# Table loads moved behind the Fourier loads, first weight cast and second x group released one adaLN block earlier, one scale moved behind the first eviction

**Profile.** One profiled execution on the slowest core, in us unless ns is written; L12 is line 12 of the kernel. 1 busy time (PEld: TensorE's weight loads), 2 busy tenths in 40 slices (PEclk: granted clock), 3 DMA queues, 4 the chain that ended last, 5 costly groups with the idle time before them and its releaser, 6 DMA issues.

```text
span 1262.8 us, 19703 instructions; the slowest of 8 cores (1249.7 to 1262.8 us)
## 1 busy us (share of the span) xinstructions
PE 1203.5 (95%) x6128; PEld 564.2 (45%) x6128; DVE 700.2 (55%) x1133; ACT 474.9 (38%) x818; POOL 318.8 (25%) x406
## 2 busy tenths in 40 slices
PE   5799689999999999998999999999998999999997
PEld 0254344444444455545444444444443444444443
DVE  0384285554857668857556355445554663564544
ACT  1384232233323458845423432334232333332322
POOL 0131022461131232201721311312225413122111
PEclk9899899999999999999999999999999999999999
DMA  8999696325465278844430331413326315124121
GB/s 272 257 256 149 169 156 145 100 84 167 138 178 195 75 239 270 272 148 128 97 110 24 109 110 62 138 42 96 97 76 141 122 45 145 59 83 118 51 84 67
DMA packets 91123, 166.59 MB, mean 132 GB/s; under 512 B 39818, under 2 KB 52490, under 8 KB 89870
## 3 DMA queue, kind: packets, MB, share of 16 engines
q1 hardware_dynamic: 80606, 138.98, 35.4%
q0 software_dynamic: 9120, 17.96, 9.5%
q10 hardware_dynamic: 1296, 8.40, 2.0%
HBM read 143.41 MB, written 31.47 MB: 138 GB/s over the span
## 4 chain that ended last, share of the span: by engine, by line
PE 86%; DMA 8%; DVE 2%; POOL 1%; issue 1%; ACT 1%; ACTq 0%; SPq 0%; POOLq 0%; DVEq 0%
PE ps L702 43%; PE ps L621 13%; PE ps L814 6%; PE ps L820 6%; PE ps L505 6%; PE ps L712 5%; DMA arena<-w_ada 3%; DMA arena<-Gd 2%; PE ps L462 2%; DMA arena<-xA 1%; PE ps L515 1%; DMA Gd<-arena 1%; DMA arena<-xB 1%; PE ps L758 1%; PE ps L780 1%
## 5 line engine op out<-in xcount | busy, mean ns | idle before, releaser
L702 PE MATMUL ps<-arena 128*128 128x512 bf16 x2688 | 606.9, 381 | 5.4 <-ACT arena L806 3.5
L702 PEld LDWEIGHTS ps<-arena 128*128 128x128 bf16 x2688 | 262.7, 98 | 321.6 <-issue 16.5
L806 ACT ACTIVATE arena<-ps 128x512 bf16<-128x512 f32 x192 | 112.1, 595 | 243.4 <-PE ps L702 203.9
L825 POOL TENSOR_TENSOR arena<-arena 128x512 bf16<-128x512 bf16 x84 | 112.7, 1341 | 295.5 <-DVE arena L823 295.4
L621 PE MATMUL ps<-arena 128*128 128x512 bf16 x768 | 171.3, 379 | 0.4 <-DVE arena L823 0.4
L817 DVE TENSOR_TENSOR arena<-ps,arena 128x512 bf16<-128x512 f32 x96 | 66.2, 690 | 189.9 <-PE ps L814 187.5
L635 ACT ACTIVATE arena<-arena 128x1024 bf16<-128x1024 f32 x48 | 50.7, 1057 | 217.8 <-DVE arena L631 217.7
L408 POOL TENSOR_TENSOR stat<-stat,eps_sb 128x1 f32<-128x1 f32 (+1 forms) x114 | 28.8, 253 | 391.4 <-ACT arena L635 290.4
L421 ACT ACTIVATE arena<-arena 128x1024 bf16<-128x1024 f32 x96 | 101.3, 1055 | 69.0 <-DMA arena<-xB 45.5
L427 DVE TENSOR_SCALAR arena<-arena,stat 128x1024 bf16<-128x1024 f32 x96 | 84.7, 909 | 69.3 <-POOL stat L410 69.1
L621 PEld LDWEIGHTS ps<-arena 128*128 128x128 bf16 x768 | 75.1, 98 | 91.1 <-issue 1.5
(11 more groups left out here) (76 smaller groups left out, 930.6 us busy)
## 6 DMA issues: line engine op xcount, KB each, us to landing
arena<-xB SPq DMA_DIRECT2D x96, 512.0 KB, 4.5
arena<-xA SPq DMA_DIRECT2D x48, 512.0 KB, 6.8
yu<-arena SPq DMA_DIRECT2D x48, 512.0 KB, 2.8
arena<-w_ada SPq DMA_DIRECT2D x24, 512.0 KB, 5.2
arena<-w_in POOLq DMA_DIRECT2D x9, 1024.0 KB, 16.4
arena<-w_ada ACTq DMA_DIRECT2D x8, 1024.0 KB, 23.9
Gd<-arena SPq DMA_DIRECT2D x48, 128.0 KB, 5.4
arena<-Gd SPq DMA_DIRECT2D x12, 512.0 KB, 8.6
```

The lines of the kernel that those rows point to most:

```text
L702: S.pe([lambda e, kc=kc: e.matmul(ps[b][:], lhsT=w_in_sb[:, sec, kc, col:col + 128], rhs=tb.hT[:, kc, :], start=(kc == 0), stop=(kc == 7)) ...
L806: S.op("act", lambda e, b=b, so=so: e.activation(out=bv(so, 512), in_=ps[b][:], func=AF.Sigmoid), reads=[("ps", b)], writes=gk(so, 1024))
L825: S.op("pool" if dmc < 7 else "dve", lambda e: e.tensor_tensor(out=tb.mg[:, dmc, :], in0=tb.mg[:, dmc, :], in1=bv(sl[1], 512), op=ALU.add) ...
```

**Timings so far.**

| what | value |
|---|---|
| time before, median of 3 | 1262.79 us (1261.84 to 1263.67) |
| profiled execution: its own time, its span (core 4) | 1264.34 us, 1262.8 us |
| TensorE busy | 1203.5 us, 95% |
| VectorE, ScalarE, GpSimd busy | 55%, 38%, 25% |
| chain that ended last | PE 86%, DMA 8%, DVE 2% |
| spans of cores 0 to 7, us | 1257.7, 1250.2, 1249.7, 1258.8, 1262.8, 1253.9, 1259.1, 1255.4 |
| TensorE's wait for Gd on cores 0, 2, 3, 4, 6, us | 7.7, 6.4, 8.4, 11.8, 9.0 |
| DMA busy share, 100 to 140 us | 0.92 to 1.06 in each 10 us |

**Computes.**

```python
mod = silu(c) @ w_ada + b_ada                      # adaLN: shift, scale, gate
h = rmsnorm(x, norm_g) * (1 + scale) + shift
a, ga, u, v, gb, ma, mb = split(h @ w_in)          # 512 x 5, 1024 x 2 columns
y_a = (real(fft2(a, positions x 128 channels)) @ w_fmix + b_fmix) * silu(ga)
v = layernorm(v, ln_g, ln_b)
y_b = u * (w_s @ v per chunk of 128 positions + b_s) * silu(gb)
out = (sigmoid(ma) * (y_a @ w_pa) + sigmoid(mb) * (y_b @ w_pb)) @ w_out
y = rmsnorm(x + gate * out, final_g)
```

**Change tried.** The load of cos, sin, wfm and the bias tables is issued after the loads of E1 and Gd, no longer ahead of them. The cast of section A waits for the landing of w_ada block 5 (before: 6), the loads of x rows 4 to 7 for that of block 6 (before: 7). `A.sc(3)`, two VectorE scales of the second x group, is issued after the first projection and its eviction, ahead of `A.sc(4)`. The broadcast rows b_adaG, ln_b, b_s and final_g come from DRAM as full tables of 128 equal rows.

```diff
     def final_tab():
-        S.dma("sp", [lambda e: e.dma_start(out=fg_bc, in_=dram_ap(final_g, 0, [[0, 128], [1, D]]))], "s_tb3", writes=["fg"])
+        S.dma("sp", [lambda e: e.dma_start(out=fg_bc, in_=final_g.ap())], "s_tb3", writes=["fg"])
...
-        tab(lnb_f, dram_ap(ln_b, 0, [[0, 128], [1, 512]]))
-        tab(bs_bc, dram_ap(b_s, 0, [[0, 128], [1, 512]]))
+        tab(lnb_f, ln_b.ap())
+        tab(bs_bc, b_s.ap())
         S.dma("sp", tabs, "s_tb2", writes=["tab2"] + ck)
...
-    w_sec(0, after=gk(wada_off[6], 512))
+    w_sec(0, after=gk(wada_off[5], 512))
...
-        def body(self, hooks):
+        def body(self, hooks, late=False):
...
                     if j % 2 == 0:
+                        if late and q == 0 and j == 0:
+                            self.sc(3)
                         self.sc(2 * q + j // 2 + 4)
                         self.sq(2 * q + j // 2 + 5)
...
-    A.load_to(8, after=gk(wada_off[7], 512))
+    A.load_to(8, after=gk(wada_off[6], 512))
...
     A.sc(2)
     A.sq(4)
-    A.sc(3)
-    A.body(hooks1)
+    A.body(hooks1, late=True)
...
     pair = (T0, TB1)
-    late_tabs()
     s3_begin(1)
     A.fe(5)
     for tb in pair:
         v_section(tb)
+    late_tabs()
     silu_section(T0, SEC["GB"], T0.sgb, T0.b)
```

More of the change, by code:

```diff
@@ L222, in build_nc @@
     b_adaT = din("b_adaT", [128, 16])
-    b_adaG = din("b_adaG", [D])
+    b_adaG = din("b_adaG", [128, D])
     norm_gT = din("norm_gT", [128, 8])
@@ L231, in build_nc @@
     ln_gT = din("ln_gT", [128, 4])
-    ln_b = din("ln_b", [512])
+    ln_b = din("ln_b", [128, 512])
     w_sT = din("w_sT", [128, 512])
-    b_s = din("b_s", [512])
-    final_g = din("final_g", [D])
+    b_s = din("b_s", [128, 512])
+    final_g = din("final_g", [128, D])
     identb = din("identb", [128, 128], BF16)
@@ L666, in gate_bias @@
     def gate_bias(n, k):
-        S.dma("sp", [lambda e: e.dma_start(out=fv(XS[k], 1024)[0:n, :], in_=dram_ap(b_adaG, 0, [[0, n], [1, D]]))],
+        S.dma("sp", [lambda e: e.dma_start(out=fv(XS[k], 1024)[0:n, :], in_=b_adaG.ap()[0:n, :])],
               "s_x%d" % k, writes=gk(XS[k], 4096))
@@ L1273 @@
         "w_pa": blk(rows_k(w_pa, 4)), "w_pb": blk(rows_k(w_pb, 4)), "w_out": blk(rows_k(w_out, 8)),
-        "b_adaT": f(b_ada[:2 * D].reshape(16, 128).T), "b_adaG": f(b_ada[2 * D:]),
+        "b_adaT": f(b_ada[:2 * D].reshape(16, 128).T), "b_adaG": f(np.tile(b_ada[2 * D:], (128, 1))),
         "norm_gT": f(norm_g.reshape(8, 128).T),
         "wfm": f(w_fmix.transpose(1, 0, 2).reshape(128, 512)),
-        "b_fmixT": f(b_fmix.T), "ln_gT": f(sgu_ln_g.reshape(4, 128).T), "ln_b": sgu_ln_b,
+        "b_fmixT": f(b_fmix.T), "ln_gT": f(sgu_ln_g.reshape(4, 128).T), "ln_b": f(np.tile(sgu_ln_b.reshape(1, 512), (128, 1))),
         "w_sT": f(w_s[:, kp][:, :, kp].transpose(2, 0, 1).reshape(128, 512)),
-        "b_s": f(b_s[:, kp].reshape(512)), "final_g": final_g,
+        "b_s": f(np.tile(b_s[:, kp].reshape(1, 512), (128, 1))), "final_g": f(np.tile(final_g.reshape(1, D), (128, 1))),
     }
```

**Effect.** Change in run time: -0.93%.

The changed kernel takes 1250.93 us (median of 4 runs, 1250.26 to 1251.92) beside 1262.82 us for the kernel before: 11.9 us less, ratio 0.9907 with a 95% interval of 0.9890 to 0.9924. The profiled execution has a span of 1249.5 us, on core 3 (1258.8 before); core 4, slowest before at 1262.8, is now at 1248.4.

The account below looks back on a forecast made before the run. TensorE, busy 95% of the span, was taken as the bound, its Gd wait the largest in the stretch changed. 9 + 2 - 1 = 10 us on the slowest core (1262.8), taken as some 9: 1254 us, range 1247 to 1261.

Parts of the forecast that it names:

- 9 us off the Gd wait: First block of Gd on the slowest core: with the tables behind Gd, it lands at about 131 us instead of 140.
- 1 us back: Start of the channel tables, about 142 us after the change: the wait for the late tables is small, 1 us lost.
- The prediction's way to the other side: Tables land too late for the channel tables, TensorE waits all of the 9 us won; then 1264 us; slower: 0.05.
- its other half: Start of the kernel: the last w_ada blocks come 3 us later, part of the way to 1264 us.
- The three waits that the prediction names: TensorE, first 155 us: 5.4 us for the w_in cast, 3.8 for the first Fourier projection eviction, 11.8 for Gd.
- 2 us for the start: Cast and x group 1 issued one adaLN block earlier, and eviction ahead of the scale: 2 us gained for both.
- the cast's wait: Cast of the first w_in section: little of its 5.4 us goes, as transfers share engines with the last w_ada blocks.
- none from the transposes: Eviction ahead of the scale frees stage one but not the transposes, which need both scales.
- The full-size tables move the same bytes: 0: Tables read from full-size DRAM copies move the same bytes, so they gain 0 us.
- cores 3 and 6, next in line, would gain 8 us or so: Cores 3 and 6 (1258.8 and 1259.1 us) wait 8.4 and 9.0 us for Gd and would gain 8 or so.
- The last step of the sum: From a 10 us gain on the slowest core to the slowest core ending some 9 us lower, at 1254 us.

**Why the prediction was right in direction and somewhat short in size.**

The main cause of the measured 11.9 us is that the first Gd block, for which TensorE stood still 11.8 us on the slowest core, no longer waits behind the late tables. Two parts of the change act on this. The table order alone, put into the kernel before, ended that wait on all cores and gave 6.9 us (ratio 0.9945, 0.9927 to 0.9963), but TensorE then waited 1.4 to 4.3 us for b_s on six cores. ln_b and b_s as full tables, alone, shortened the Gd wait to 2.7 to 5.6 us and gave 3.4 us (0.9973, 0.9958 to 0.9988); with the order they shorten the wait for b_s instead. Order and all full tables without the earlier start gave 10.2 us (0.9919, 0.9903 to 0.9936). 6.9 and 3.4 make 10.3, but each interval is about 2 us wide on either side, so whether the two add up or overlap a little stays open.

Point by point, against 1254 us predicted and 1250.93 measured:

- The forecast took 9 us off the Gd wait of the slowest core, with the block landing at about 131 us. The wait fell from 11.8 us to none on that core and to 0.7 or less on all, and TensorE began on the block at 124.8. The mechanism was right, the term short by 3 us; and the wait had cost 1.8 us more, in matmuls at the lower clock behind it, for which the forecast had no term.
- It gave 1 us back where the tables are now waited for. In the changed kernel that wait is 2.8 us on the slowest core, 2.0 and 1.7 on two others and none on the other five. On the slowest core the granted clock sinks to 0.69 across it, so the channel tables behind it take 3.6 us instead of 2.2; on core 4, which waited 2.0 us, it stayed at 1.00. Right in kind, too small for the core that ends last. The prediction's way to the other side, a wait for the tables as long as the 9 us won, came true only to that extent, and its other half not at all: the wait for the w_ada blocks, 11.7 to 13.9 us over the cores, stayed at 12.2 to 14.7. The three waits that the prediction names leave out this one, the longest; as the change hardly moves it, the sum does not suffer.
- It counted 2 us for the start, little of it from the cast's wait and none from the transposes. With the cast, the x loads and the scales put back, the kernel took 1251.82 us, so what the start leaves is 0.9 us by the times, 1.5 by the ratios, and not resolved. The cast's wait did shrink little, as forecast. The transposes of the second x group do start 2.3 and 3.3 us earlier on cores 3 and 4, and the first Gd block 4.3 and 4.0 us earlier; but b_s lands only 0.7 us earlier, and of the gain 0.8 and 1.8 us are left at the channel tables that need it. With only the scales put back the time was 1251.26 us: the eviction ahead of them brought nothing that shows, since the transposes need both scales, as argued.
- The step that failed is "The full-size tables move the same bytes: 0". Same bytes did not mean same time. Two of them alone gave 3.4 us; all four taken out of the changed kernel cost 4.9 us (1255.83 us). While the two rows were read on core 4, 17.1 us from the landing of wfm to that of b_s, the DMA engines were busy 0.98 and moved 147 GB/s in all; with the full tables it took 9.6 us, at 1.04 and 212 GB/s. A sign of it was in the trace before: from 120 to 128 us the engines of core 4 were busy 0.88 to 0.95 and moved 105 to 108 GB/s, where they moved 320 from 136 to 140 us. That sign did not yet tell the rows from the casts beside them.
- The forecast that cores 3 and 6, next in line, would gain 8 us or so held: they gained 9.3 and 10.4, and core 3 is now the slowest. Core 4 gained 14.4. On it TensorE reached the first Gd block 4.0 us earlier, the block's wait of 11.8 and its 1.8 of lower clock went, and 2.0 came back for b_s: 15.6 us, and its channel tables start 15.3 earlier.
- The last step of the sum is loose: the terms give 10 us for the slowest core and so 1252.8, and the prediction says 9 and 1254 without a reason. That the forecast came within 3 us of the measured time is in part luck, as its errors partly cancel: the Gd wait and the full tables gave more than was counted, and the wait for the tables took more.

The Trainium skill, "DMA: Bandwidth & Descriptors", section "Rules for kernel authors", says of repeated elements that a source may repeat (a broadcast). This case's runs agree that it may, and show its price: 3.4 us for two tables of 256 KB ahead of a load that TensorE waits for.

What stays open: why reading one row 128 times is slow, whether by the row's place in memory or by something else in the transfer; no run here tells that. Nor was the price of b_adaG and final_g measured by itself, and why SyncE is held for 8 us at the first table's issue behind the Gd loads, which on the slowest core stands on the chain ahead of b_s, was not tried.

**What to carry to other kernels.**

Look at what stands ahead of an awaited load in the same queue, and move behind it what is needed later; then look whether the moved load is now the one waited for. Count transfers by the time between landings and not by bytes: here two tables of 256 KB came through in 11.5 to 17.1 us when each was one row read 128 times, and in 8.7 to 13.9 us when the rows were repeated in DRAM, which costs only memory. An earlier start is worth what is left of it at the next wait for a transfer: here some 4 us at 125 us of the span became 0.8 to 1.8 at the next such wait, and 0.9 to 1.5, within the noise, at the end.

**What the runs showed of the hardware that was not expected.**

A transfer of 256 KB from one repeated 2 KB row took 6.9 us between its neighbour's landing and its own (core 4, kernel before); from a full table, in the same place of the queue and with the same casts in the kernel, b_s landed 3.0 us after ln_b (121.7 and 118.7 us). Over the eight cores it is 3.4 to 6.9 us (median 5.6) from the row and 2.1 to 7.0 us (median 3.0) from the table, so single cores can come out alike. Behind the Gd loads the difference is smaller: on the cores where TensorE waited for b_s, it took 8.5 to 10.7 us from a repeated row and 7.5 to 9.0 us from a full table.

Waits of TensorE of 2.8 and 3.1 us (changed kernel, core 3; order alone, core 6) were followed by some 3 us of matmuls at half the rate (0.43 us a pair against 0.22), so that these two cost about half of themselves again. Waits of 2.0 us (changed kernel, core 4), 2.2 and 2.5 us (order alone, cores 2 and 4) were followed by pairs at the full rate, and one of 2.0 us (all rows broadcast again, core 1) by pairs at 0.43 us: what a wait of 2 to 3 us costs cannot be told from its length alone.

Of each pair of cores 0-1, 2-3, 4-5 and 6-7 one ended 4.4 to 9.0 us later than the other in all four executions of the changed kernel, and which one changed: core 3 ended at 1249.5, 1240.8, 1240.3 and 1247.4 us, core 2 at 1242.4, 1247.5, 1249.1 and 1243.0. What settles it is not shown; a single core can only be compared between two executions if it has the same place in its pair in both.
